# Hybrid GDN / mLSTM / memory-attention block: other work between the last head's inversion levels

**Profiler page.** One profiled execution on the slowest core, in us unless ns is written; L12 is line 12 of the kernel. 1 busy time (PEld: TensorE's weight loads), 2 busy tenths in 40 slices (PEclk: granted clock), 3 DMA queues, 4 the chain that ended last, 5 costly groups with the idle time before them and its releaser, 6 DMA issues.

```text
span 562.0 us, 11998 instructions; the slowest of 8 cores (555.3 to 562.0 us)
## 1 busy us (share of the span) xinstructions
PE 538.6 (96%) x4883; PEld 492.6 (88%) x4883; DVE 383.3 (68%) x1005; ACT 309.3 (55%) x646; POOL 43.5 (8%) x73
## 2 busy tenths in 40 slices
PE   7779999999999999999999999999999999998994
PEld 3558899988999889999889998899988999997984
DVE  4776698718528698457775686765788738877683
ACT  4667774427557266561736916286446656472822
POOL 4321100000001001010001100011000101000001
PEclk9999999999999999999999999999999999999898
DMA  7952054831701515301250063220443500554601
GB/s 202 236 173 76 0 171 144 221 84 32 196 1 50 162 34 153 76 1 13 82 152 2 1 156 89 81 72 2 133 102 82 155 0 19 149 154 152 225 1 38
DMA packets 75577, 54.40 MB, mean 97 GB/s; under 512 B 16561, under 2 KB 73728, under 8 KB 75522
## 3 DMA queue, kind: packets, MB, share of 16 engines
q1 hardware_dynamic: 73298, 53.28, 34.1%
q10 hardware_dynamic: 2224, 0.36, 0.4%
HBM read 52.32 MB, written 1.31 MB: 95 GB/s over the span
## 4 chain that ended last, share of the span: by engine, by line
PE 77%; DVE 8%; DMA 7%; issue 3%; ACT 2%; SPq 1%; POOL 0%; POOLq 0%; ACTq 0%; DVEq 0%
PE ps L1646 32%; PE ps L1640 25%; DMA w_raw<-in_w_in 3%; PE ps L1797 2%; PE ps L2066 2%; PE ps L2060 1%; PE ps L2079 1%; DMA xn_raw<-in_w_out 1%; PE ps L1661 1%; DVE w_lo L1081 1%; PE ps L2052 1%; DVE block_step L1384 1%; DVE b_inv L1387 1%; PE ps L1776 1%; DMA inverse<-b_inv 1%
## 5 line engine op out<-in xcount | busy, mean ns | idle before, releaser
L1646 PE MATMUL ps<-w_hi,xn_hi 128*128 128x256 f32 x512 | 152.1, 297 | 1.0 <-DVE w_lo L1081 1.0
L1646 PE MATMUL ps<-w_lo,xn_hi 128*128 128x256 f32 x512 | 148.4, 290 | 0.0
L1646 PE MATMUL ps<-w_hi,xn_lo 128*128 128x256 f32 x512 | 148.3, 290 | 0.0
L1081 DVE TENSOR_TENSOR w_lo<-w_raw,w_hi 128x512 fp32r<-128x512 f32 x156 | 100.9, 682 | 7.6 <-ACT w_hi L753 7.4
L1646 PEld LDWEIGHTS ps<-w_hi,xn_hi 128*128 128x128 f32 x512 | 97.7, 191 | 2.0 <-DVE w_lo L1081 1.4
L1646 PEld LDWEIGHTS ps<-w_hi,xn_lo 128*128 128x128 f32 x512 | 97.6, 191 | 0.6
L1646 PEld LDWEIGHTS ps<-w_lo,xn_hi 128*128 128x128 f32 x512 | 97.8, 191 | 0.4
L1640 PE MATMUL ps<-xn_hi,w_hi 128*128 128x512 f32 (+1 forms) x240 | 90.1, 376 | 0.0
L1640 PE MATMUL ps<-xn_hi,w_lo 128*128 128x512 f32 (+1 forms) x240 | 89.5, 373 | 0.0
L1640 PE MATMUL ps<-xn_lo,w_hi 128*128 128x512 f32 (+1 forms) x240 | 89.5, 373 | 0.0
L753 ACT ACTIVATE w_hi<-w_raw 128x2048 fp32r<-128x2048 f32 (+1 forms) x40 | 74.7, 1872 | 5.4 <-DMA w_raw<-in_w_in 4.2
(11 more groups left out here) (335 smaller groups left out, 1037.3 us busy)
## 6 DMA issues: line engine op xcount, KB each, us to landing
w_raw<-in_w_in SPq DMA_DIRECT2D x19, 1024.0 KB, 6.3
w_raw<-in_w_in SPq DMA_DIRECT2D x24, 512.0 KB, 5.7
x_in<-in_x SPq DMA_DIRECT2D x8, 512.0 KB, 9.2
w_raw<-in_w_mem_kv SPq DMA_DIRECT2D x4, 1024.0 KB, 7.9
w_raw<-in_w_out SPq DMA_DIRECT2D x6, 512.0 KB, 6.3
xn_raw<-in_w_out SPq DMA_DIRECT2D x3, 640.0 KB, 4.7
x_in<-in_mem SPq DMA_DIRECT2D x2, 512.0 KB, 7.7
xn_raw<-in_w_out SPq DMA_DIRECT2D x2, 512.0 KB, 9.2
```

The source lines that it names most:

```text
L1081: ins = dve.tensor_tensor(low, raw_of(s)[at], high_of(s)[at].bitcast(F32), ALU.subtract)
L1646: return pe.matmul(dst, (xh, xh, xl)[term][:, k, :], (wh, wl, wh)[term][:, k, :], start=(j == 0), stop=(j == UNIT - 1))
```

**Timings so far.**

| what | value |
|---|---|
| three runs | 562.9, 565.08, 607.18 us |
| profiled execution, time | 563.72 us |
| its span, slowest core (core 4) | 562.0 us |
| spans of the eight cores | 555.3 to 562.0 us |
| granted TensorE clock of the cores | 0.985 to 0.991 |
| PE busy | 538.6 us (96%), 4883 instructions |
| DVE busy | 383.3 us (68%) |
| ACT busy | 309.3 us (55%) |
| POOL busy | 43.5 us (8%) |

**Reference program.**

```python
hn = rms_norm(x, norm_g)                      # (1024, 1024)
proj = hn @ w_in                              # q, k, v, gates of three head groups
# gated DeltaNet, 6 heads; chunks of 64 in the reference
t_mat = tril(k_beta @ k.T * decay, -1) + eye  # unit lower triangular, per chunk and head
u = solve(t_mat, v * beta);  w = solve(t_mat, k_beta * exp(gc))
# scan over chunks: v_new = u - w @ s;  o = q_dec @ s + attn @ v_new;  s = s * gl + k_dec.T @ v_new
o_gdn = rms_norm(o_gdn) * silu(g_z)
# mLSTM, 6 heads: chunkwise state, then the o-gate, a norm and a z-gate
h_ml = rms_norm(h_ml * sigmoid(m_o)) * silu(m_z)
o_mem = softmax(xq @ mem_k.T) @ mem_v * silu(x_z)     # 4 heads
h = x + concat([o_gdn, h_ml, o_mem]) @ w_out          # 2048 -> 1024
return rms_norm(h, final_norm_g)
```

**Patch.** One projection unit (the third o-gate slot, `MO[2]`) is listed in the last phase in place of the one before; the order of all units stays. The last head's levels get 72 projection products in place of 48, unevenly, and 10 output products at their end, which the chain then has fewer. In the last head VectorE inverts the 16-row blocks before it does the attention gate and any quarter, splits 6 quarters after it where it had split 3 before and 3 after, and leaves out 2 further ones ahead of the levels and 1 inside them, which the later calls make up for. The normalisation of the mLSTM head before (`m_norm`) comes after the b6 step in place of the t5 step. The output's waits are spread over its first column groups.

```diff
-    [(GK, 5), GZ[2], MZ[2], (MK, 4), MO[2]],
-    [XZ[1], (MK, 5)],
+    [(GK, 5), GZ[2], MZ[2], (MK, 4)],
+    [MO[2], XZ[1], (MK, 5)],
...
 FILL_LAST = dict([("vt", 20), ("d0", 50), ("d1", 50), ("d2", 48)]
-                 + [(f"{s}{l}", 8) for l in range(BLOCK_LEVEL, LEVELS) for s in ("b", "t")])
+                 + [("b4", 12), ("t4", 12), ("b5", 14), ("t5", 12), ("b6", 16), ("t6", 6)])
...
+                inverted(h)
                 if h == GH - 1:
                     dve.wait_ge(S["x_silu"], 1)
                     ox_z = own[:, O_XZ:O_XZ + XW]
                     dve.tensor_tensor(ox_z, ox_z, own[:, O_XQ:O_XQ + XW], ALU.mult).then_inc(S["mixed"], 1)
-                    lo_quarters(QUARTERS * FIRST_OUT + 3)
-                inverted(h)
                 if h == GH - 1:
                     lo_quarters(QUARTERS * FIRST_OUT + 6)
                 next_keys(h)
-                if h == GH - 1:
-                    split_lo(FIRST_OUT + 1)
-                else:
+                if h < GH - 1:
                     spare(cum, "d1", "d2", 0)
                 masked_back(h)
...
-                if l == 5 and h == GH - 1:
-                    m_norm(h - 1)
...
-                spare(cum, "t5", "b6", 2 if cum else 1)
+                if cum:
+                    spare(cum, "t5", "b6", 2)
                 dve.wait_ge(S["g_a"], ABOVE * h + 3)
                 dve.tensor_scalar(flat(xx)[64:P, :], ps[64:P, 2, :], -1.0, None, ALU.mult).then_inc(S["g_x"], 1)
                 own_pairs(h)
...
                 spare(cum, "b6", "t6", 1)
+                if h == GH - 1:
+                    m_norm(h - 1)
...
-            IN_LEVELS = 0
-            IN_CHAIN = 4 * UNIT + 2 * UNIT
+            IN_LEVELS = 10
+            IN_CHAIN = 6 * UNIT - IN_LEVELS
...
-                        if r == 0 and k == 0:
+                        if r == 0 and k == 0 and i == 0:
+                            pe.wait_ge(S["unit_out"], ALL_UNITS - 1)
+                        if r == 0 and k == 0 and i == 2:
                             pe.wait_ge(S["unit_out"], ALL_UNITS)
+                        if r == 0 and k == 0 and i == 3:
                             pe.wait_ge(S["m_state"], MH)
...
-                if h == GH - 1 and step in LEVEL_STEPS:
-                    output(IN_LEVELS * (LEVEL_STEPS.index(step) + 1) // len(LEVEL_STEPS))
-                elif h == GH - 1:
+                if h == GH - 1 and step == "t6":
+                    output(IN_LEVELS)
+                elif h == GH - 1 and step in CHAIN_STEPS:
                     output(IN_LEVELS + IN_CHAIN * (CHAIN_STEPS.index(step) + 1) // len(CHAIN_STEPS))
```

More of the change, by code:

```diff
@@ L1924, in _ @@
                             for k in range(first, last) for term in range(TERMS)])
-            LEVEL_STEPS = [f"{s}{l}" for l in range(BLOCK_LEVEL, LEVELS) for s in ("b", "t")]
             CHAIN_STEPS = [f"{s}{c}" for c in range(NC) for s in ("r", "y", "s")]
-            IN_LEVELS = 0
-            IN_CHAIN = 4 * UNIT + 2 * UNIT
+            IN_LEVELS = 10
+            IN_CHAIN = 6 * UNIT - IN_LEVELS
             def output(upto):
```

**Estimate beforehand.** TensorE was taken to bound the kernel, busy 538.6 us of a 562.0 span. Gains of 3.1 and 0.5 us against losses of 0.4 and 0.6 gave minus 2.6 from near 564: 561.3 us, range 557.8 to 565.0.

**After the run.** The kernel now needs 2.0% more time.

The kernel after took 573.75 us (median of four runs, 573.36 to 575.89); the four runs of before had a median of 565.06. The ratio on record is 1.0195, with a 95% interval of 1.0171 to 1.0219: slower beyond doubt, but the interval does not settle whether by over 2%. The ratio is not the quotient of the medians: 573.75 is 1.0154 times 565.06, and 1.0188 times 563.14, the median of 19 runs of before that stood beside the first experiments. The size of the loss is known no better than that, some 9 to 11 us. The table is of each profiled execution; its busy times are those of the slowest core.

What follows compares the result with a forecast made beforehand.

Steps and rivals of the forecast that it cites:

- The sum: Whole kernel: minus 3.1 up to the last projection product, minus 0.5 after it, plus 0.4, plus 0.6: minus 2.6 us.
- lost cover in phase 4: Phase 4, where VectorE is nearly full: fewer products to cover its work, plus 0.4 us.
- The worst case that I named: Late quarters and the earlier chain meet unarrived weights, the clock falls anyway, and the time is 566 us.
- The inversion "about 3.0 us earlier": Last head: the inverse starts about 3.0 us earlier, so its round trip keeps pace with a phase 4 shorter by 2.8.
- The levels: Last head's levels: 1.6 us of idle time, 0.5 of smaller gaps and about 1.0 of half clock go, minus 3.1.
- The tail: Last chunk: three quarters split later land there, plus 0.6 us.
- that chain through the weight load: After 519 us: half clock costs 2.5 us, but the chain runs through a 7.89 us weight load; only 0.5 counted.

Runs made afterwards that it cites:

- the first experiments: Four follow-ups run together: after with MK 5 split first 568.11 us; after with unit back 563.54; before with inversion ahead 563.05; before with unit moved 568.93.

**Why the prediction was wrong.**

**The main cause.** The change cost 11.0 us by the recorded ratio (1.95% of 563; 8.7 and 10.6 us by the medians against 565.06 and 563.14), and the forecast was a gain of 2.6. Taking one projection unit out of phase 4, the work of the head before the last, moved two things that the program places by phase 4's plan. Three quarters of the last projection slot's split (MK 5) were left for the last head, where the change had put the inversion of the blocks ahead of every quarter: TensorE waited 12.2 us for 1.82 us of VectorE work, and ran its next 22 products at 0.228 us each in place of the 0.120 that the same products take at a granted clock of 1.00. And the load of the first output slot fell behind the blocks' round trip on the DMA queue, so ScalarE stood 5.4 us in front of it. In the kernel after, the longer stall hid this; with the split mended, TensorE waited 2.4 to 4.6 us for the unit that ScalarE copied late. With the split alone put first the kernel took 568.11 us (ratio to before 1.0083), with the load put back too 563.15 (1.0005), and the changed kernel with only the unit back in phase 4 took 563.54 (1.0003).

**The step that failed.** The sum charged the move of the unit into the last phase with 0.4 us of lost cover in phase 4 and put nothing for the weights of the slots behind it. It took it that VectorE has its quarters done when TensorE comes to them, as in the kernel before. In place of nothing stood 12.2 us of waiting and about 2.4 of half clock on the slowest core, and in the mean of the eight cores the last projection product came about 9 us later than before, where 2.7 sooner was forecast. In the trace before, the three quarters ahead of the inversion are already those of the first output slot, so MK 5 was complete; that this hung on the length of phase 4 stood in the plan, not in any row. The worst case that I named, at 566 us, had the three quarters put off to the last chain meet unarrived weights; it was the right kind of trouble in the wrong slot. The lost cover of 0.4 us is not seen: in the four profiles with the unit moved, the query product at the end of phase 4 came 3.2 to 4.6 us sooner than before, where 2.4 was forecast, and in two profiles without the move 0.8 and 1.2 us sooner. (A slip of the sum itself: 564 less 2.6 is 561.4, not 561.3.)

**The inversion "about 3.0 us earlier".** Wrong in size, and of no use where it came true. I had VectorE start the inversion of the blocks sooner by the 1.90 us of quarters and 1.11 us of idle time ahead of it. VectorE was free sooner, but its first step waits for the blocks' round trip through memory: 4.25 us idle on the slowest core of the kernel after. With the inversion put ahead and nothing else changed, the first step came 5.18 us after the blocks were sent off, against 6.27 before (means of eight cores), so 1.1 us sooner in place of 3.0, and the kernel took 563.05 us against 563.14. TensorE had waited at most 0.4 us for the inverse, so little more than that was to be won. The Trainium skill, page "Perfetto Trace Analysis", section "Optimization Strategy", says to find the gaps of the engine that one optimises for, to look which semaphore each waits for, and then to make that dependency start sooner or complete faster. The traces agree: TensorE's gap at the inverse was 0.4 us at most, and the stretch in front of it stayed at 25.6 us against 25.7.

**The levels.** Near in size. I gave 3.1 us for idle time and half clock in the last head's levels, up to the last projection product, by taking two pieces of work from ahead of a negation on VectorE and by adding products. In the kernel after, the stretch from the first level to that product took 14.9 us with 24 projection products more than before, which took 14.6; at 0.12 us each that is 2.9 us of work in 0.3 us more, or 2.6 us won. The 1.6 us that TensorE waited for the negation are gone and the granted clock is 1.00 there. With the same changes but the unit back in phase 4, and so some 7 projection products fewer in the levels, the stretch took 14.1 us. Whether the freed negation or the added products did it, no run separates.

**The tail.** Near in size. Three quarters split later in the last chunk were given 0.6 us; the stretch from the last head's query product to the end went from 15.0 to 15.8 or 15.9 us in each kernel with that part of the change, and stayed at 15.0 or 15.1 in the two without it. No run moved those quarters alone, so that they are the cause is argued.

**The gain, once the two orders are mended.** Even then nothing is left in the time: 563.15 us against 563.26 (ratio 0.9985 to 1.0026), where my sum would have it 2.6 below. Of the sum, 1.6 us came in the mean of the eight cores of one profile each (556.6 against 558.2): by the unrounded means 2.2 up to the last projection product (forecast 2.7), 0.2 in the last chain (forecast 0.5), less 0.8 at the end (forecast 0.6). Over the 10 and 12 runs that the ratio compares the mean span was 556.6 against 557.7. But the slowest core sets the time, and its span was 561.4 against 561.0 in the mean of the same runs. The profile of one of its two slowest cores shows the last chain in front of its weights: TensorE waited 3.0 us for a tile (mdm) that ScalarE makes behind the split of a late output weight, and the last projection product lay 32.0 us ahead of the last head's query product, against 26.2 on the fastest core. I had named that chain through the weight load and still priced it at a gain of 0.5. That the arrival of these weights is what holds the slowest core is argued from this wait; no run moved that load, so it stays open. An earlier chain is not all that brings the wait: before it was 0.6 us at most, but 3.1 and 3.6 us on two cores with the inversion put ahead alone.

**In-order engines.** Both losses have one form: a short piece of work stands behind a long wait in the queue of one engine, 1.82 us of splitting behind 4.25 us of idle time and 7 of inversion on VectorE, a copy behind 5.45 us of waiting for a weight load on ScalarE. The Trainium skill, page "TensorE: Matmul & The Clock Gate", section "Architectural detail: the array is 16× 32×32, not 1× 128×128", says that the queues of these two engines are strictly first in, first out. The timelines agree: with the split put first, ScalarE copied the unit at 489.91 us, behind the wait that ended at 486.00.

**What to carry to other kernels.**

Where splits and loads are placed by a plan, moving one unit across a phase moves them too: before pricing such a move, list for each engine's queue what the plan now puts in a different order, and check that each operand of the next phase is complete before the first long wait of the engine that makes it. Work that stands ahead of an operation costs nothing while that operation waits for a transfer, and an operation that the bounding engine hardly waits for brings nothing by starting sooner, so read the operation's own releaser and its waiters before counting its queue as a gain. And a reading from the slowest core of one profile each is to be held against the other cores: the inversion put ahead started no sooner on the slowest core and 1.1 us sooner in the mean.

**What the runs showed of the hardware.**

The arrival of one and the same output weight load varied more than the gains at stake: the one on the chain that ended last took 7.89 us on the slowest core before, 9.88 after, 10.43 with the split first and 8.93 with both orders mended (9.94 on another core of that profile), from one profile each. The small round trip of the blocks varied as well: with the inversion put ahead alone, from the issue of its first leg to the first step that used it, 4.32 to 6.37 us over the eight cores of one profile.

TensorE's granted clock fell from 1.00 to 0.50 (2.4 to 1.2 GHz) in the stall, while no product ran: it was 1.00 from 480 to 482 us and 0.75 from 482 to 484, with TensorE idle in both, and 0.50 from 484 to 496. What this cost lies in the 5.01 us of products from 491.85: 22 products at 0.228 us in place of 0.120 are about 2.4 us. It was 1.00 in every window from 500 to 532 us.
